# Expert weights of a decoder trunk loaded two tiles at a time

## The edit

A load now brings two tiles: 28672 bytes a partition into one of five double buffers. A gate or up load takes rows 2p and 2p+1 of a 256-row block to partition p, so each packet reads one contiguous stretch; the gathered features follow that order, and with it the write of the normalised rows (two interleaved halves in place of four quarters). A load is released after its second tile. In down, experts of three chunks go through the blocks in pieces that alternate between joint and third chunk, with even groups of the third. Gathers multiply with 64 columns of weights at a time (the first), 32 (within the first item) or 128 (the others), instead of 32 throughout. The item in the loop gathers its own rows at its start, and the last item gathers none for a later one. The last load of all comes in three pieces; before, the last tile came in two.

```diff
-FILL_ORDER = (0, 1, 8, 9, 2, 3, 4, 5, 6, 7)
+FILL_ORDER = (0, 4, 1, 2, 3)
-AREA_SLOTS = 4
-SLOT = EDIM
-LOADS = 2 * DT + 2 * GROUPS
+AREA_SLOTS = 2
+TILE = EDIM
+SLOT = 2 * TILE
+PAIRS = DT // 2
+LOADS = 2 * PAIRS + GROUPS
...
+def down_order(third):
+
+    if not third:
+        return [(True, n) for n in range(BLOCKS)]
+    order = []
+    for n0 in range(0, BLOCKS, 2 * SPAN_TILES):
+        for joint, first, last in ((True, 0, 3), (False, 0, 2), (True, 3, 4), (False, 2, 4), (True, 4, 7), (False, 4, 8),
+                                   (True, 7, 10), (False, 8, 10), (True, 10, 11), (False, 10, 12), (True, 11, 14), (False, 12, 14)):
+            order += [(joint, n0 + n) for n in range(first, last)]
+    return order
...
-                        src = a["moe_w_" + kind][0][bass.ds(e, 1), t * P:(t + 1) * P, :].rearrange("o d f -> (o d) f")
+                        src = a["moe_w_" + kind][0][bass.ds(e, 1), u * 2 * P:(u + 1) * 2 * P, :].rearrange(
+                            "o (p r) f -> (o p) (r f)", r=2)
...
-                        sp.dma_start(slot[:, 0:SLOT - D], w[:, c0:c0 + SLOT - D]).then_inc(arrived, 16)
-                        sp.dma_start(slot[:, SLOT - D:SLOT], w[:, c0 + SLOT - D:c0 + SLOT]).then_inc(last_rows_full, 16)
+                        for first, last, signal in ((0, TILE, arrived), (TILE, SLOT - D, middle_rows_full),
+                                                    (SLOT - D, SLOT, last_rows_full)):
+                            sp.dma_start(slot[:, first:last], w[:, c0 + first:c0 + last]).then_inc(signal, 16)
...
             with act.Fori(E - 1, items) as i:
+                rows_copied(i - 1)
                 item(i)
...
-                        rows, gain = [v.rearrange("p (t q f) -> p q t f", q=GROUPS, f=QUAD)[:, q, :, :]
-                                      for v in (x[:, tb, :], gain_row[:, :])]
...
+                        rows, gain = [v[:, cols].rearrange("p (f r) -> p r f", r=2) for v in (x[:, tb, :], gain_row)]
...
-                for t in range(joint):
-                    w = load(m0 + t, i, k)
-                    for b in parts:
-                        ins = part(b, t, w)
-                    load_done(ins, m0 + t)
+                for u in range(joint):
+                    w = load(m0 + u, i, k)
+                    for r in range(2):
+                        for b in parts:
+                            ins = part(b, 2 * u + r, w[:, r * TILE:(r + 1) * TILE])
+                    load_done(ins, m0 + u)
...
-                    if j == 0:
-                        gather("gather", chunks(i + 1) * QUAD, i)
-                    if j == 1 and begun:
+                w = []
+                for joint, n in down_order(third):
+                    if joint and n == SPAN_TILES and isinstance(i, int) and i < E - 2:
+                        gather("gather", chunks(i + 1) * QUAD, i, 4 if i == 0 else 1)
+                    if joint and n == (2 * SPAN_TILES if isinstance(i, int) else SPAN_TILES) and begun:
                         results_back(i)
...
+                        if joint != third and c0 + HALF == SLOT:
+                            load_done(ins, 2 * PAIRS + at)
...
             with pe.Fori(E - 1 - BEFORE_LOOP, later) as k:
+                gather("gather", LIGHT_CAP, k + (BEFORE_LOOP - 1))
                 item(k + BEFORE_LOOP, False, k)
```

More of the change, by code:

```diff
@@ L143 @@
 COUNTED = np.cumsum(COUNTS).tolist()
-LOAD_ENDS = {DT - 1: "g", 2 * DT - 1: "u", LOADS - 1: "y"}
+LOAD_ENDS = {PAIRS - 1: "g", 2 * PAIRS - 1: "u", LOADS - 1: "y"}
 def load_end(m, i):
@@ L375, in none_back, with moved @@
     return int(b < GROUPS and not (isinstance(i, int) and i == 0))
+def moved(key, b, i):
+    if isinstance(i, int) and i < E - 2 or b >= HALF_T // 2:
+        return 0
+    return {"gather": 1, "back": -1}.get(key[0], 0)
 IN_LOOP = {"g", "u", "y", "next", "back", "gather"}
@@ L496, in build @@
         hid_high, hid_low = hid[:, 0:2 * HALF], hid[:, 2 * HALF:4 * HALF]
-        pitch = 2 * unit_size
+        pitch = 4 * unit_size
         slots = ([raw_area[:, n * SLOT:(n + 1) * SLOT] for n in range(AREA_SLOTS)]
                  + [late_area[:, n * pitch:n * pitch + SLOT] for n in range(AREA_SLOTS)]
-                 + [free_later[:, n * SLOT:(n + 1) * SLOT] for n in range(2)])
+                 + [free_later[:, 0:SLOT]])
         spare = [late_area[:, n * pitch + SLOT:(n + 1) * pitch] for n in range(AREA_SLOTS)]
@@ L566, in build @@
         head_sums = [work[:, n * HALF:(n + 1) * HALF] for n in range(2)]
-        w0 = 2 * SLOT - TB * D - 4096
+        w0 = SLOT - TB * D - 4096
         act_up = work[:, w0:w0 + CHUNKS * SPAN]
@@ L571, in build @@
         y_joint = work[:, w0:w0 + HALF]
[L572 to L575, removed]
+        y_third, back_joint = spare[1][:, 0:HALF], spare[1][:, HALF:HALF + SEQ]
+        back_third = work[:, w0 + HALF:w0 + HALF + SEQ]
+        gathered = [spare[0][:, part * HALF_T * CAP:(part + 1) * HALF_T * CAP].rearrange("p (t s) -> p t s", t=HALF_T)
+                    for part in range(2)]
+        place = spare[0][:, DT * CAP:(DT + TB) * CAP].rearrange("p (t s) -> p t s", t=TB)
         x_gained = [kv_area[:, n * HALF:(n + 1) * HALF] for n in range(TB)]
@@ L584, in build @@
         load_full = [sem(f"load_full{n}") for n in range(SLOTS)]
+        middle_rows_full = sem("middle_rows_full")
         last_rows_full = sem("last_rows_full")
@@ L662, in begin @@
             if looped(key):
-                pe.wait_ge(psum_free[b], ahead_of(i, FREES[b], LIGHT_FREES[b]) + (n - none_back(b, i)))
+                pe.wait_ge(psum_free[b], ahead_of(i, FREES[b], LIGHT_FREES[b]) + (n + moved(key, b, i) - none_back(b, i)))
             elif n > 0:
@@ L672, in full @@
             b, n, _ = USES[key]
-            eng.wait_ge(psum_full[b], ahead_of(i, FILLS[b], LIGHT_FILLS[b]) + (n + 1 - none_back(b, i)) if looped(key) else n + 1)
+            eng.wait_ge(psum_full[b], ahead_of(i, FILLS[b], LIGHT_FILLS[b]) + (n + 1 + moved(key, b, i) - none_back(b, i))
+                        if looped(key) else n + 1)
             return bank[:, b, :]
@@ L680, in taken @@
             b, _, n = USES[key]
-            eng.wait_ge(psum_free[b], ahead_of(i, FREES[b], LIGHT_FREES[b]) + (n + 1 - none_back(b, i)) if looped(key) else n + 1)
+            eng.wait_ge(psum_free[b], ahead_of(i, FREES[b], LIGHT_FREES[b]) + (n + 1 + moved(key, b, i) - none_back(b, i))
+                        if looped(key) else n + 1)
         def used(eng, n):
@@ L858, in slot_clear @@
                     sp.wait_ge(low_done, N_MOE - RAW + last)
-                elif n < AREA_SLOTS + SPLIT:
-                    used(sp, N_MOE - SPLIT + n - AREA_SLOTS)
+                elif n == AREA_SLOTS:
+                    used(sp, N_MOE - SPLIT)
+                    used(sp, N_MOE - SPLIT + 1)
                 elif n < 2 * AREA_SLOTS:
                     used(sp, N_MOE - 1)
-                elif n == 2 * AREA_SLOTS:
+                else:
                     full(sp, ("oT1", 0))
-                else:
                     full(sp, ("oT1", FT // 2 - 1))
@@ L875, in expert_loads @@
                     slot, arrived = slots[n], load_full[n]
-                    if m < 2 * DT:
-                        kind, t = ("gate", "up")[m // DT], m % DT
-                        src = a["moe_w_" + kind][0][bass.ds(e, 1), t * P:(t + 1) * P, :].rearrange("o d f -> (o d) f")
+                    if m < 2 * PAIRS:
+                        kind, u = ("gate", "up")[m // PAIRS], m % PAIRS
+                        src = a["moe_w_" + kind][0][bass.ds(e, 1), u * 2 * P:(u + 1) * 2 * P, :].rearrange(
+                            "o (p r) f -> (o p) (r f)", r=2)
                         sp.dma_start(slot, src).then_inc(arrived, 16)
@@ L881, in expert_loads @@
                     w = a["moe_w_down"][0][bass.ds(e, 1), :, :].rearrange("o (p r) d -> (o p) (r d)", p=P)
-                    c0 = (m - 2 * DT) * SLOT
+                    c0 = (m - 2 * PAIRS) * SLOT
                     if m == LOADS - 1 and parted(i):
-                        sp.dma_start(slot[:, 0:SLOT - D], w[:, c0:c0 + SLOT - D]).then_inc(arrived, 16)
-                        sp.dma_start(slot[:, SLOT - D:SLOT], w[:, c0 + SLOT - D:c0 + SLOT]).then_inc(last_rows_full, 16)
+                        for first, last, signal in ((0, TILE, arrived), (TILE, SLOT - D, middle_rows_full),
+                                                    (SLOT - D, SLOT, last_rows_full)):
+                            sp.dma_start(slot[:, first:last], w[:, c0 + first:c0 + last]).then_inc(signal, 16)
                         continue
@@ L1205, in _, with rows_copied @@
             nc.scalar.preload_act_table(ACT.Silu)
+            def rows_copied(i):
+                cap = (chunks(i + 1) if isinstance(i, int) else LIGHT_CHUNKS) * QUAD
+                for part in range(2):
+                    p = full(act, ("gather", part), i)
```

(70 more changed lines are left out.)

## The program it belongs to

```python
SEQ, D_MODEL, N_EXPERTS, TOP_K, EXPERT_DIM = 256, 1024, 8, 2, 3584

def swiglu(h, w_gate, w_up, w_down):
    return (jax.nn.silu(h @ w_gate) * (h @ w_up)) @ w_down

def moe_swiglu(h, router, w_gate, w_up, w_down):
    t = h.reshape(B * S, D)
    ...
    for e in range(N_EXPERTS):
        out = out + combine[:, e:e + 1].astype(t.dtype) * swiglu(t, w_gate[e], w_up[e], w_down[e])
```

## Where the time went without the edit

| | |
|---|---|
| median of 3 runs | 1229.54 us (1228.23 to 1229.57) |
| profiled execution, its span | 1230.08 us, 1228.3 us |
| TensorE busy | 1185.1 us (96%) |
| chain that ended last | PE 75%, DMA 17%, DVE 4%, issue 2% |
| read from memory | 416.86 MB, 340 GB/s over the span |
| granted TensorE clock | 0.99 |

### Its profile

The page is one execution under the profiler, slowest core; times in us unless marked ns, Lnnn a source line. Parts: engine busy times, 40 slices in busy tenths (PEclk is TensorE's granted clock), DMA queues, the critical chain, the costliest instruction groups (busy, mean ns, idle before and its releaser), DMA issues.

```text
span 1228.3 us, 22470 instructions
## 1 busy us (share of the span) xinstructions
PE 1185.1 (96%) x10156; PEld 615.4 (50%) x10156; DVE 388.0 (32%) x679; ACT 244.9 (20%) x363; POOL 18.1 (1%) x28
## 2 busy tenths in 40 slices
PE   9999999999999999999999997999999799999977
PEld 7888888889877443233333332344323233332322
DVE  5967766567775202002002100200210110021012
ACT  6675444354563010000010010001000000000001
POOL 3000000000110000000000000000000000000000
PEclk9999999999999999999999999999999899999989
DMA  9746664566349799899999999999999999999994
GB/s 313 254 137 193 202 195 132 188 208 205 106 166 402 298 409 366 346 428 426 426 425 426 426 426 425 425 427 425 425 426 427 425 425 426 426 424 427 426 426 169
DMA packets 75312, 419.39 MB, mean 341 GB/s; under 512 B 4406, under 2 KB 38304, under 8 KB 50640
## 3 DMA queue, kind: packets, MB, share of 16 engines
q1 hardware_dynamic: 74592, 416.65, 84.5%
q10 hardware_dynamic: 416, 1.09, 0.3%
q0 software_dynamic: 208, 0.20, 0.1%
HBM read 416.86 MB, written 1.06 MB: 340 GB/s over the span
## 4 chain that ended last, share of the span: by engine, by line
PE 75%; DMA 17%; DVE 4%; issue 2%; ACT 1%; POOL 1%; POOLq 0%; DVEq 0%; SPq 0%
PE bank L1851 74%; DMA late_area<-in_moe_w_up 6%; DMA raw_area<-in_moe_w_up 6%; DMA late_area<-in_moe_w_gate 3%; DMA free_later<-in_moe_w_up 3%; DVE free_later L1437 1%; ACT free_later L1084 1%; DMA free_later<-bias_dram 1%; PE bank L1894 0%; DMA bias_dram<-free_later 0%; DVE split_area L732 0%; DVE free_later L763 0%; DVE peak L1447 0%; POOL split_area L956 0%; POOL free_later L938 0%
## 5 line engine op out<-in xcount | busy, mean ns | idle before, releaser
L1851 PE MATMUL bank<-split_area 128*128 128x512 f32 (+1 forms) x1848 | 331.0, 339 | 1.1 <-DVE split_area L1336 0.8
L1851 PE MATMUL bank<-raw_area,late_area 128*32 128x448 f32 (+2 forms) x2612 | 309.2, 558 | 11.6 <-DMA raw_area<-in_moe_w_up 11.6
L1851 PE MATMUL bank<-late_area 128*32 128x448 f32 (+2 forms) x2576 | 301.7, 554 | 7.4 <-DMA late_area<-in_moe_w_up 6.9
L1851 PEld LDWEIGHTS bank<-split_area 128*128 128x128 f32 x1848 | 283.4, 189 | 42.6 <-issue 4.5
L1851 PEld LDWEIGHTS bank<-raw_area,late_area 128*32 128x32 f32 (+1 forms) x2612 | 102.2, 114 | 209.9 <-issue 202.4
L1851 PEld LDWEIGHTS bank<-late_area 128*32 128x32 f32 (+1 forms) x2576 | 100.8, 113 | 199.8 <-issue 199.2
L1851 PE MATMUL bank<-free_later,late_area 128*32 128x448 f32 (+3 forms) x1340 | 166.8, 563 | 8.8 <-DMA free_later<-in_moe_w_up 8.1
L732 DVE TENSOR_TENSOR split_area<-raw_area,split_area 128x2048 fp32r<-128x2048 f32 (+1 forms) x56 | 122.7, 2195 | 47.3 <-ACT split_area L710 47.3
L710 ACT CAST split_area<-raw_area 128x2048 fp32r<-128x2048 f32 (+1 forms) x59 | 107.9, 1836 | 72.2 <-PE bank L1851 70.1
L1851 PEld LDWEIGHTS bank<-free_later,late_area 128*32 128x32 f32 (+2 forms) x1340 | 55.3, 118 | 115.0 <-issue 107.9
L1736 DVE COPY next_slots<-bank 96x3 f32<-96x3 f32 x8 | 1.2, 156 | 339.8 <-PE bank L1851 339.8
(11 more groups left out here) (202 smaller groups left out, 426.4 us busy)
## 6 DMA issues: line engine op xcount, KB each, us to landing
raw_area<-in_moe_w_gate SPq DMA_DIRECT2D x28, 1792.0 KB, 28.4
late_area<-in_moe_w_up SPq DMA_DIRECT2D x26, 1792.0 KB, 32.4
late_area<-in_moe_w_down SPq DMA_DIRECT2D x26, 1792.0 KB, 34.9
raw_area<-in_moe_w_down SPq DMA_DIRECT2D x25, 1792.0 KB, 35.8
late_area<-in_moe_w_gate SPq DMA_DIRECT2D x24, 1792.0 KB, 28.5
raw_area<-in_moe_w_up SPq DMA_DIRECT2D x24, 1792.0 KB, 29.0
free_later<-in_moe_w_up SPq DMA_DIRECT2D x14, 1792.0 KB, 28.5
free_later<-in_moe_w_gate SPq DMA_DIRECT2D x12, 1792.0 KB, 29.9
```

What stands on the lines that cost most here:

```text
L1851: return nc.tensor.matmul(out, lhsT, rhs, start=start, stop=stop, **kw)
```

## Forecast, written ahead of the run

From the second expert on the weight stream was taken to set the time. First expert -0.4, stream -1.5 and end -1.9 us sum to -3.8 us: 1225.7 us, range 1217 to 1231 us.

## Timing with the edit

The edit saved 0.62% of the run time.

The changed kernel takes 1222.81 us (median of 5 runs, 1222.42 to 1223.58) against 1229.54 us: a ratio of 0.9938, 95% interval 0.9927 to 0.995. Measured a second time it took 1223.23 us, a ratio of 0.9944 (0.9926 to 0.9963). The profiled execution has a span of 1221.0 us against 1228.3, 7.3 us less.

The account below looks back on a forecast made before the run.

Parts of the forecast that it names:

- the first expert: First expert: third chunk's saving of 1.9 us against pairs let go about 1.5 us later, -0.4 us for everything behind it.
- the stream of expert weights: Weight stream: same bytes in packets twice as long, some 12,300 packets fewer, taken as -1.5 us though no row prices it.
- the end: After the last up tiles: the gather for an expert that doesn't exist goes away, -1.9 us.
- One reading in the prediction: Steady stretch: transfer engines at 1.01 of their time and 426 GB/s, with TensorE waiting for tiles in the light experts.
- the third chunk's saving: First expert's down: third chunk in even groups, 7 pairs instead of 8 in two spans, 0.5 us a span, 1.9 us in all.
- the cost of releasing pairs: First expert: a pair is released as a whole, so its first tile is let go about 1.5 us later.
- then works without a gap: End: last up tiles land at 1178.14 and TensorE has no waits after, so removing the 1.99 us gather gains 1.9 us.
- The strongest way to a slower kernel: Third chunk gains nothing, pairs cost 4.3 us, loop's gather 2 us, against 1.9 us at the end: 1234 us; slower 0.13.

## Review

### Why the prediction was right in direction and range, and short in size

The forecast was 1225.7 us (1217 to 1231) from three terms: -0.4 us in the first expert, -1.5 us in the stream of expert weights and -1.9 us at the end, 3.8 us in all. The kernel became 6.7 us faster. In one profile of each kernel the parts are about -6.7 us for the packets, +1.4 us for the rest of the stream, -1.67 us for an earlier start of the first expert, which no term had, and -0.3 us at the end. That is 7.3 us together, as in the spans of the two profiles. No term came out at its size, and that the terms for the first expert and its start nearly cancel is luck.

**The main cause is the length of the packets: about 6 us.** The prediction had the right mechanism, that the stream of expert weights sets the time and that a fixed cost in each packet is paid half as often, but no row priced it, and it took 2 ns a packet, 1.5 us. This is the term that was mis-sized. Moving the same weights in the same double buffers with 14336-byte packets brought the rate back from 429.7 to 426.0 GB/s and the time to 1228.83 us (0.9987 of before, against 0.9938); with 7168-byte packets it was 418.7 GB/s and 1240.05 us. On each of 16 engines the rates of the kernel before, of the changed one and of the one with 7168-byte packets come to 538.8, 1067.7 and 273.9 ns for packets of 14336, 28672 and 7168 bytes. Each step that doubles the length costs a little less than twice the time: 9 to 10 ns a packet do not depend on its bytes. The number of transfers is not the cause: with short packets for gate and up alone, two thirds of the stream, in as many transfers as the changed kernel has, 61% of the gain in bytes was lost, and the kernel took 1226.76 us (0.9970 of before).

The Trainium skill, "DMA: Bandwidth & Descriptors", section "Where 436 GB/s comes from", gives 435.2 GB/s as the ceiling of the 16 ports to the on-chip buffer. An estimate from the rates above agrees with it: 14336 bytes in the 528.9 ns that remain without the fixed cost are 434 GB/s on 16 engines. No run here moves that much; the longest packets moved 430 GB/s.

One reading in the prediction does not come out of the row it names: from 600 to 700 us TensorE was busy in all 100 us, so this row does not show it waiting for tiles. Over 540 to 1140 us it was busy for 580 of the 600 us, so it did wait, but elsewhere.

**The first expert: -0.4 us forecast, for the third chunk's saving less the cost of releasing pairs.** The third chunk in even groups was to save 1.9 us of TensorE's time; the down product of the first expert went from 41.70 us (473.02 to 514.72) to 41.18 (471.38 to 512.56), 0.5 us. Its end before is the start of the next expert:

```profile
514.72 6.20 PE L1851 MATMUL bank<-raw_area,late_area 128*32 128x448 f32 x64
```

Releasing whole pairs was to cost 1.5 us. Between the kernel before and the changed one with 14336-byte packets, which have the same rate, the stream went from 777.53 to 778.91 us: a net cost of 1.4 us where a gain of 0.4 was forecast. But that is one profile of each, the second of them of the longest of ten executions, and four profiles of kernels with the packets of 28672 bytes spread over 1.3 us (772.21 to 773.55), so this size is uncertain, and how much of it is due to the release of pairs is not shown. Not foreseen was the start: the first gate product came 1.67 us earlier in the profiled execution, since a pause of 1.69 us behind the first gather is missing. Before, it stood between the small products that follow this gather:

```profile
398.57 0.20 PE L1851 MATMUL bank<-token,late_area 128*32 128x3 f32 x2
400.45 0.29 PE L1851 MATMUL bank<-token,late_area 128*32 128x3 f32 x10 [1.69 <-issue]
```

With that gather put back to its old width the pause did not return, so what ended it stays open. The start also differs between executions by more than that: 398.52 to 404.95 us in the profiles of the changed kernel and its variants.

**The end: -1.9 us forecast, 0.3 us measured.** That TensorE "then works without a gap" after the last up tiles, so that the removed gather's time is gained, is the step that failed. It was so before, but not after. The useless gather did go, and TensorE was ready for down at 1177.4 us; there it waited 2.38 us for the first pair of down tiles, which lands as a whole, and did the next span at a granted clock of 0.78, in 7.93 us instead of 6.23. Against that stands the old kernel's own slow stretch, 9.12 us at a clock of 0.67 for the last up products behind its wait of 5.46 us, now 6.22 us. Without that wait little more would have been gained, since the third of the four pairs of down tiles sets a limit behind it. In a second profile of the changed kernel the wait for the first pair was only 0.69 us, and TensorE then waited 0.98 us for the third pair, 25.6 us after its start on the last up tiles. With the first pair split in two there was no wait for it; TensorE waited 1.84 us for the third pair, 25.7 us after the last up tiles, and the kernel gained nothing clear (1224.23 us). Behind that point come 12.2 us of down products that can't start sooner. Before, TensorE began on the third and the fourth span of down without a wait:

```profile
1205.07 6.23 PE L1851 MATMUL bank<-late_area 128*64 128x512 f32 x28
1211.13 6.18 PE L1851 MATMUL bank<-raw_area,late_area 128*64 128x512 f32 x28
```

The first of these lines lies 26.9 us after the last up tiles, so removing work ahead of it could bring at most some 1.3 us. In the first profile of the changed kernel it brought 0.8: the last span of down began 32.2 us after the last up tiles (1203.31 us) instead of 33.0. Another 0.5 us was lost from there to the end, 17.7 us instead of 17.2, which nothing here explains. So the stream bounds the end too, down to the second half of the last down.

**The strongest way to a slower kernel** (1234 us) needed a full tile's loss from pairs, 4.3 us, and no gain in the third chunk. The third chunk gained 0.5 us, the loss in the stream was about 1.4 us net, and the packets outweighed both.

### What to carry to other kernels

Where a stream of transfers is busy all the time, compare kernels by the bytes moved in a long stretch, not by the busy share: 1.01 and 1.00 hid a difference of 0.9%. Price a fixed cost per packet from two packet lengths at the same bytes before sizing such a change; here 9 to 10 ns made the step from 14336 to 28672 bytes worth about 6 us, and the step from 7168 to 14336 about twice that, 11 us. When work is taken from the end of a kernel, ask what the last transfers allow: work taken away in front of a late landing can come back as a wait.

### What the runs showed of the hardware that was not expected

The granted clock at the start of the first expert is not the same from execution to execution. From 396 to 400 us it was 1.00 in the changed kernel and 0.50, the lower level of 1.2 GHz, in the one whose loads come as two transfers, in the same stage of the program, which is alike in both; columns are the stretch, its length, PE, PEld, DVE, ACT, POOL, clock, transfer share, GB/s.

```profile
396.00:400.00 4.00, 4.00 (x89) 3.24 (x92) 2.96 (x16) 0.48 (x1) 0.00 (x0) 1.00 1.05 449
```

```profile
396.00:400.00 4.00, 4.00 (x42) 3.22 (x42) 1.77 (x11) 0.00 (x0) 0.00 (x0) 0.50 1.03 431
```

In both, TensorE had waited 0.62 us and then 0.84 to 0.85 us on VectorE's routing steps just before. The same 64 gather products took 2.86 us in the first and 4.81 us in the second, two products ahead of them 1.10 and 2.05 us, and the first gate product came 2.69 us later. What decides between the two is not shown.
